# A gated encoder block on eight cores: order of transfers, products by parts, and an earlier spread of norms

## What was changed

The transfers of strips 10 and 11 are issued before the two halves of the memory, not between and behind them. The queries' swap also waits for W_lo of strip 11. In the first four strips, each block's twelve matmuls are issued by part over the four strips, and each part waits only for its own operands; strip 4 is issued in three parts of eight matmuls, of which the first two wait for W_hi alone. VectorE copies x's norms into rows before W_lo of strip 7 and 8, not behind them.

```diff
--- before.py
+++ after.py
@@ -205,13 +205,13 @@
             load(4)
             load(5)
             sp.dma_start(EARLY[:], early[:, :]).then_inc(early_loaded, 16)
-            for s in range(6, 10):
+            for s in range(6, 12):
                 load(s)
             for j in range(2):
                 part = slice(j * half, (j + 1) * half)
                 sp.dma_start(mem_x[:, part], memT[:, part]).then_inc(mem_loaded[j], 16)
-                load(10 + j)
-            for s in range(12, FF0 + 4):
+                load(12 + j)
+            for s in range(14, FF0 + 4):
                 if s == 26:
                     sp.dma_start(C[:], small[:, :]).then_inc(rest_loaded, 16)
                 load(s)
@@ -293,19 +293,35 @@
 
                 for k in range(KC):
                     j = k // 2
-                    pe.wait_ge(sig["half_lo"], k + 1)
-                    pe.wait_ge(sig["h_ready"], k + 1)
-                    for i in range(TOGETHER):
-                        w = slice((k % 2 * TOGETHER + i) * P, (k % 2 * TOGETHER + i + 1) * P)
-                        t = slice(k * TH + (HALO if i else 0), (k + 1) * TH)
-                        out = bank(i, T if i else TH)
-                        pe.matmul(out, W_hi[j][:, w], H_hi[:, t], start=k == 0, stop=False)
-                        pe.matmul(out, W_hi[j][:, w], H_lo[:, t], start=False, stop=False)
-                        last = pe.matmul(out, W_lo[j][:, w], H_hi[:, t], start=False, stop=k == KC - 1)
+                    for part, (w_of, x_of) in enumerate(((W_hi, H_hi), (W_hi, H_lo), (W_lo, H_hi))):
+                        if part == 0:
+                            pe.wait_ge(sig["half_hi"], k + 1)
+                        elif part == 1:
+                            pe.wait_ge(sig["h_ready"], k + 1)
+                        else:
+                            pe.wait_ge(sig["half_lo"], k + 1)
+                        for i in range(TOGETHER):
+                            w = slice((k % 2 * TOGETHER + i) * P, (k % 2 * TOGETHER + i + 1) * P)
+                            t = slice(k * TH + (HALO if i else 0), (k + 1) * TH)
+                            last = pe.matmul(bank(i, T if i else TH), w_of[j][:, w], x_of[:, t],
+                                             start=k == 0 and part == 0, stop=k == KC - 1 and part == 2)
                     if k % 2:
                         last.then_inc(sig["strip_done"], 1)
 
+            def strip_by_parts(s, out, src, pitch, first, width):
+
+                for part, (w_of, x_of) in enumerate(((W_hi, src[0]), (W_hi, src[1]), (W_lo, src[0]))):
+                    pe.wait_ge(sig["w_lo" if part == 2 else "w_hi"], s - HALVED + 1)
+                    for k in range(KC):
+                        t = slice(k * pitch + first, k * pitch + first + width)
+                        last = pe.matmul(out, w_of[s % W_SLOTS][:, k * P:(k + 1) * P], x_of[:, t],
+                                         start=k == 0 and part == 0, stop=k == KC - 1 and part == 2)
+                last.then_inc(sig["strip_done"], 1)
+
             def proj(s):
+                if s == Q_S:
+                    strip_by_parts(s, bank(4, T), H_both, TH, HALO, T)
+                    return
                 if s >= V_S:
                     bank_free(s)
                 at, width = (0, TH) if s == V_S else (HALO, T)
@@ -923,10 +939,9 @@
                 dve.wait_ge(sig["z_tanh"], 1)
                 dve.scalar_tensor_tensor(z_g[:], z_y[:], 1.0, z_raw[:], ALU.add, ALU.mult).then_inc(sig["z_ready"], 1)
 
-            for s in range(7, V_S + LO_AHEAD):
+            rows_of(x_rows, ST_RSTD, 3, sig["x_rstd"], sig["x_rows_ready"])
+            for s in range(7, V_S + LO_AHEAD + 1):
                 split_lo(s)
-            rows_of(x_rows, ST_RSTD, 3, sig["x_rstd"], sig["x_rows_ready"])
-            split_lo(V_S + LO_AHEAD)
             dve.wait_ge(sig["x_rstd_ready"], 1)
             evict(V_S, v_raw[:], bank(V_S % 2, TH), x_rstd_bc[:])
             def evict_tokens(s, dst, src, c):
@@ -1258,6 +1273,7 @@
             pool.wait_ge(sig["x_ms"], 1)
             power(st[:, ST_RSTD:ST_RSTD + 3], st[:, ST_MS:ST_MS + 3], 3, sig["x_rstd"])
             pool.wait_ge(sig["act_evicted"], 5)
+            pool.wait_ge(sig["w_lo"], 11 - HALVED + 1)
             swap_halves(q_rot, q_raw, sig["q_swapped"])
 
             pool.wait_ge(sig["mem_ms"], 1)
```

## The program it belongs to

```python
h = rms_norm(x, attn_norm_g)
q_a, k_a, v_a, z_b, q_m = jnp.split(h @ w_in, IN_SPLITS, axis=-1)
o_a = swa_sink_attention(rope(q_a, positions), rope(k_a, positions), v_a, swa_sinks)   # window of 2 chunks
o_b = spatial_gating(jax.nn.gelu(z_b), sgu_ln_g, sgu_ln_b, sgu_w_s, sgu_b_s)
k_m, v_m = jnp.split(rms_norm(mem, mem_norm_g) @ w_mem_kv, 2, axis=-1)
o_m = memory_cross_attention(q_m, k_m, v_m)
gates = jax.nn.sigmoid(h @ w_gate + b_gate)          # three gates per channel
merged = gates[0] * (o_a @ wb_a) + gates[1] * (o_b @ wb_b) + gates[2] * (o_m @ wb_m)
x = x + merged @ w_out
hf = rms_norm(x, ffn_norm_g)
x = x + jnp.square(jax.nn.relu(hf @ w_ff1)) @ w_ff2
return rms_norm(x, final_norm_g)
```

## The kernel as it stood

| | before |
|---|---|
| time, median of 3 runs | 378.55 us (377.61, 378.55, 394.63) |
| span of the profiled execution, slowest core | 376.4 us |
| spans of the 8 cores | 374.1 to 376.4 us |
| TensorE busy | 366.3 us (97%) |
| VectorE busy | 269.8 us (72%) |
| ScalarE busy | 211.6 us (56%) |
| GpSimd busy | 25.4 us (7%) |
| TensorE busy from 0 to 75 us | 72.00 us |
| TensorE busy from 360 to 376.4 us | 9.64 us |
| bytes moved by DMA | 68.85 MB, mean 183 GB/s |

### Its profile

How to read it: one execution, slowest core, us unless ns; L and a number is a source line. 1 busy time by engine, 2 the same in 40 slices (tenths; PEclk the granted TensorE clock), 3 DMA queues, 4 the chain that set the end, 5 groups by cost and what they waited for, 6 DMA issues and landing times.

```text
span 376.4 us, 6068 instructions; the slowest of 8 cores (374.1 to 376.4 us)
## 1 busy us (share of the span) xinstructions
PE 366.3 (97%) x2369; PEld 328.5 (87%) x2369; DVE 269.8 (72%) x407; ACT 211.6 (56%) x366; POOL 25.4 (7%) x37
## 2 busy tenths in 40 slices
PE   7999999999999999999999999999999999999992
PEld 5999999999999999998888888888888888888881
DVE  2985689988897756999978864578436774388652
ACT  4872796577656653525665944466345653465431
POOL 0050000100200002560000000000000000000000
PEclk9999999999999999999999999999999999999998
DMA  7989666565434464455686666456664557555502
GB/s 194 323 247 270 216 202 199 194 204 155 140 106 163 131 205 137 144 165 167 185 263 178 195 233 200 151 167 192 248 189 149 172 178 270 167 166 171 167 2 111
DMA packets 19500, 68.85 MB, mean 183 GB/s; under 512 B 2256, under 2 KB 2384, under 8 KB 19472
## 3 DMA queue, kind: packets, MB, share of 16 engines
q1 hardware_dynamic: 19008, 67.51, 56.6%
q0 software_dynamic: 320, 0.69, 0.7%
q10 hardware_dynamic: 144, 0.26, 0.2%
HBM read 66.72 MB, written 1.05 MB: 180 GB/s over the span
## 4 chain that ended last, share of the span: by engine, by line
PE 80%; DMA 7%; DVE 4%; issue 3%; POOL 2%; ACT 1%; SPq 1%; POOLq 0%; DVEq 0%; ACTq 0%
PE PS L464 20%; PE PS L465 10%; PE PS L234 8%; PE PS L537 7%; PE PS L536 7%; PE PS L538 7%; PE PS L235 7%; PE PS L236 7%; DMA RAW<-weights 7%; DVE W_lo L809 2%; PE PS L277 1%; SPq L204 1%; POOL z_raw L1276 1%; DVE z_raw L1135 1%; POOL z_raw L1274 1%
## 5 line engine op out<-in xcount | busy, mean ns | idle before, releaser
L809 DVE TENSOR_TENSOR W_lo<-RAW,W_hi 128x1024 fp32r<-128x1024 f32 x116 | 144.7, 1248 | 39.6 <-ACT W_hi L564 39.2
L564 ACT ACTIVATE W_hi<-RAW 128x1024 fp32r<-128x1024 f32 x116 | 122.1, 1055 | 79.7 <-PE PS L538 41.1
L464 PE MATMUL PS<-H,W_hi 128*128 128x512 f32 x256 | 90.7, 399 | 0.0
L465 PE MATMUL PS<-H,W_lo 128*128 128x256 f32 x256 | 71.9, 281 | 0.0
L234 PE MATMUL PS<-H,W_hi 128*128 128x256 f32 (+1 forms) x240 | 69.9, 291 | 0.1
L235 PE MATMUL PS<-H,W_hi 128*128 128x256 f32 (+1 forms) x240 | 68.1, 284 | 0.0
L236 PE MATMUL PS<-H,W_lo 128*128 128x256 f32 (+1 forms) x240 | 68.1, 284 | 0.0
L464 PEld LDWEIGHTS PS<-H,W_hi 128*128 128x128 f32 x256 | 48.1, 188 | 11.9
L234 PEld LDWEIGHTS PS<-H,W_hi 128*128 128x128 f32 x240 | 45.9, 191 | 3.1 <-issue 2.3
L465 PEld LDWEIGHTS PS<-H,W_lo 128*128 128x128 f32 x256 | 48.4, 189 | 0.1
L235 PEld LDWEIGHTS PS<-H,W_hi 128*128 128x128 f32 x240 | 45.9, 191 | 0.0
(11 more groups left out here) (188 smaller groups left out, 608.4 us busy)
## 6 DMA issues: line engine op xcount, KB each, us to landing
RAW<-weights SPq DMA_DIRECT2D x116, 512.0 KB, 3.7
XW<-xw SPq DMA_DIRECT2D x7, 416.0 KB, 9.1
mem_x<-memT SPq DMA_DIRECT2D x2, 512.0 KB, 11.4
yT<-G SPq DMA_DIRECT2D x3, 256.0 KB, 2.4
C<-small SPq DMA_DIRECT2D x1, 640.0 KB, 5.2
XW<-XW POOLq DMA_DIRECT2D x4, 128.0 KB, 9.9
mem_x<-gfin SPq DMA_DIRECT2D x1, 512.0 KB, 6.5
XW<-xw SPq DMA_DIRECT2D x1, 448.0 KB, 4.0
```

The costliest lines, as they stand in the source:

```text
L464: pe.matmul(out, wh, src[:, k, :, :].rearrange("p v t -> p (v t)"), start=start, stop=False)
L465: return pe.matmul(out[:, 0:T], wl, src[:, k, 0, :], start=False, stop=stop)
L564: act.activation(W_hi[s % W_SLOTS][:], RAW[s % RAW_SLOTS][:], ACT.Copy).then_inc(sig["w_hi"], 1)
L809: dve.tensor_tensor(lo[:], raw, f32(hi[:]), ALU.subtract).then_inc(sig["w_lo"], 1)
```

## A guess before measuring

The prediction took TensorE to bound the kernel, busy 366.3 us of a 376.4 us span. Its terms of 0.7, 0.3 and 0.2 us sum to 1.2 us gained; it forecast 377.1 us, range 375.6 to 378.8 us.

## Timing with the edit

The edit hardly moved the run time (-0.29%).

| | before | after |
|---|---|---|
| time, median of 7 runs each, same chip | 378.33 us | 376.96 us |
| ratio after / before | | 0.9971, 95% interval 0.9960 to 0.9983 |
| span of the profiled execution, slowest core | 376.4 us | 375.6 us |
| TensorE busy, slowest core | 366.3 us | 366.0 us |
| TensorE busy from 0 to 75 us, core 6 | 72.00 us | 73.38 us |

The kernel became faster by 0.29%, that is 1.1 us (378.33 x 0.0029). Both kernels had single runs near 393 us, which the ratio leaves out.

What follows compares the result with a forecast made beforehand.

Steps and rivals of the forecast that it cites:

- the sum: Idle pieces of TensorE in the first 50 us: 0.7, 0.3 and 0.2 us, together 1.2 us gained.
- The first two terms: First strips: second block starts on W_hi without W_lo, at most 0.7 us; fifth strip likewise need not wait, 0.3 us.
- Behind that, TensorE is full until the last stretch, so the gain should reach the end.: After the first 50 us TensorE has no idle time to speak of, so the 1.2 us should reach the end.
- The third term: First memory product waited 0.2 us for the memory's low part; with strips ten and eleven transferred first, 0.2 us is gained.
- The later swap of the queries: Queries' swap, issued at 25.14 us before, moves later; claimed off TensorE's path, long before the gates use the queries; no gain counted.
- The norms of x: Spreading of x's norms, moved by the change; claimed to be work off TensorE's path; no gain counted.
- The rival: Query swap held to about 40 us lands late; VectorE starves TensorE some 3 us; 381.3 us; no chance of its own given.

## Review

### Why the prediction was right in its total and wrong in its split

The prediction forecast 377.1 us, within 2%; the kernel takes 376.96 us, 1.1 us less than before (ratio 0.9971, 0.9960 to 0.9983), where 1.2 us were summed: 1.0 from taking products by parts, 0.2 from the order of transfers. The 377.1 us do not follow from that sum, as 1.2 us off the 378.55 us measured before the forecast is 377.35 us; the sum is what is judged here.

The main cause of the gain is the order: strip 11 and the memory come to ScalarE and VectorE in time, and TensorE no longer waits for them. By "the order" is meant both that strips 10 and 11 are transferred before the memory and that GpSimd's swap of the queries waits for W_lo of strip 11. With the order of the transfers and the swap's wait undone and all else kept, the ratio to the kernel before was 0.9992 (0.9982 to 1.0003); 0.8 of the 1.1 us are gone (378.33 x 0.0021). With the order and the early norms alone, without the parts, it was 0.9978 (0.9969 to 0.9987), 0.8 us faster than before. The parts put TensorE ahead by 1 us, and that lead is kept only with the order; the parts alone gave 0.9995 (0.9986 to 1.0005). The same shows in the spans of all eight cores, averaged over the runs behind each ratio: 375.85 us before, 375.53 us with the parts alone, 375.57 us with the order and the norms without the parts. With the parts and either half of the order they were 374.69 and 374.91 us, for 375.94 us before beside them. So on the average core each of the two alone gave 0.3 us, and both together 1.0 to 1.25 us; on the slowest core, which sets the time, the order gave more by itself, 0.8 us, as it removes the waits of the late cores.

*The first two terms, 0.7 us for the second block and 0.3 us for the fifth strip, for starting on W_hi.* The mechanism was right, and the lead has the size that was summed. TensorE started the sum of squares behind the fifth strip at 22.3 us on average of six kernels that hold the parts (medians of eight cores from 21.94 to 22.47), and at 23.3 us on average of two without them (23.05 and 23.55): 1.0 us. The two without them differ by 0.5 us although their first strips are the same instructions, so the 1.0 is good to about that.

*"Behind that, TensorE is full until the last stretch, so the gain should reach the end."* This step failed as it stood. TensorE was full in the profile before because the next late arrival, strip 11, was on the median core just not late enough to show: ScalarE began to round it at 38.98 us, where 39.2 was needed. With the parts alone it was as late as before (39.20 us), TensorE came for it sooner, and five cores waited there or at the memory behind it instead of three; the gate strips began at 56.97 us, where they had begun at 56.86. The prediction did expect the order to protect the lead, and it does (33.32 us with the change), but it priced the protection at 0.2 us and the lead at 1.0.

*The third term, 0.2 us for the order.* This is the term that was mis-sized: 0.8 us measured, whether the order is taken from the whole change (0.9992 against 0.9971) or put in without the parts (0.9978 against 1). It was read from one bracket of one core. Even without any lead, three cores waited there before the change, and the first memory product of core 6 began 22.61 us behind its sum of squares and not 22.22, which is 0.4 us and not 0.2. And VectorE works in order, so that it stayed late behind a late strip 11. On the three cores that had waited, TensorE took 6.02 to 6.05 us from the first gate strip to the first scores, 6.64 us from there to the memory's sum of squares, and 73.34 or 73.35 us from there to the branches. On the two cores whose strip 11 came earliest (35.90 and 36.86 us) it took 5.85, 6.5 and 73.25 us, 0.4 us less in all; the other three lie between, with 0.2 us more than those two. From the sum of squares to the last row of TensorE the slowest core took 346.36 us before, and 345.68 us with the order and the norms but without the parts.

*The later swap of the queries, "off TensorE's path".* Its own instructions were, but not what it did to the transfers. The prediction credited the order of the transfers alone; the runs show the swap's wait to be its equal. With the memory's transfers first again and the swap held, the kernel took 377.17 us, a ratio of 0.9948 (0.9934 to 0.9962); with the strips first and the swap early 377.21 us, 0.9954 (0.9941 to 0.9966); with neither 378.53 us, 0.9992. Either brings strip 11 in before it is needed (36.9 and 35.6 us, for 39.1 with neither).

*The norms of x, whose copy into rows was moved ahead and called "off TensorE's path".* The lead made them part of it: TensorE came to the spreading before the rows and waited 0.72 us on core 2, the slowest core after the change, and 0.32 us on core 0. With the copy put back behind strip 7 five cores waited, up to 1.39 us, but the ratio was 0.9965 (0.9953 to 0.9978), which shows no worth of this item. The time by itself, 377.57 us against 376.96 us, would leave it up to 0.6 us, so its worth stays open.

*The sum.* The terms as measured, 1.0 and 0.8 us, make 1.8 us; the change's own ratio shows 1.1. The waits found in its profile and not foreseen are those for the rows, and at 116 us those for probabilities that VectorE had just scaled, 0.68 us on core 4 and 0.23 us on core 2; the waits at 116 us appear in no other kernel's profile. And the 1.1 us itself may be low: the kernels with the parts and half of the order gained 1.7 and 2.0 us on theirs, more than the whole change, but in absolute time they took 377.21 and 377.17 us against its 376.96 us. The difference lies in the kernel before, 378.33 us beside the change and 378.88 us beside them. So the agreement of 1.2 with 1.1 is partly luck. What the parts add to the rest is known roughly: 0.3 us by the change's ratio against 0.9978, 0.5 to 1.1 us by those of the three other kernels that hold the parts and at least half of the order (0.9965, 0.9954, 0.9948).

*The rival, that the held swap lands so late that VectorE starves TensorE, 381.3 us.* It did not come: on core 6 the swap left at 36.70 us and VectorE used it at 53.62 us; a swap's transfer landed in a median of 6.9 us after its issue, where it had taken 9.9 us.

### What to carry to other kernels

An idle piece removed early is only a lead; follow it to the next thing that arrives by its own clock, here a transfer, and work out by when that must be ready once the engine comes sooner. What has to be earlier can be made so in more than one way: undoing one part alone may cost nothing while undoing it with its twin costs the gain, so undo them together before calling either of them idle. And where the time is that of the slowest of eight cores, read each wait on all of them: 0.2 us on one core stood for 0.8 us in the time.

### What the runs showed of the hardware that was not expected

The queues are not separate where it counts. Strip 11 travels on SyncE's queue and the swap, 512 KB in four transfers, on GpSimd's; holding the swap back, with the memory still first, let strip 11 be rounded at 36.9 us and not 39.1. Moving the two memory transfers (1 MB, on the same queue) alone gave 35.6 us, and both together 33.3 us. The shares of 2.2 and 3.5 us add up to the 5.8 us. By the Trainium skill, page "DMA: Bandwidth & Descriptors", section "Issuing engines are not separate DMA queues", transfers run on the same 16 DMA engines and interleave, whichever engine issued them; these traces agree.

GpSimd's power of x's norms took 0.88 us on all eight cores before the change and up to 1.48 us after it. The timelines of VectorE and GpSimd on core 2 after the change:

```profile
24.01 1.23 DVE L825 TENSOR_TENSOR W_lo<-RAW,W_hi 128x1024 fp32r<-128x1024 f32 x1 [2.35 <-ACT W_hi L580]
25.16 0.16 DVE L879 TENSOR_SCALAR neg_sink<-XW 128x4 f32<-128x4 f32 x1
26.02 0.55 DVE L830 COPY x_rows<-st 128x384 f32<-128x384 f32 x1 [0.70 <-POOL st L1259]
```

```profile
24.51 1.47 POOL L1259 TENSOR_TENSOR st<-st,mh 128x3 f32<-128x3 f32 x1 [1.42 <-ACT st L583]
```

W_lo ends at 25.24 and the power at 25.98, 0.74 us later. It is the same on core 6 (24.76 and 25.51), and with the norms' copy put back late on cores 2 (24.62 and 25.36) and 4 (25.77 and 26.51), whenever the power had begun. Before the change VectorE ran nothing beside the power on seven cores, and on the eighth only the last 0.02 us of another instruction. The power's end thus hangs on the end of the subtraction that was under way when the power began. One that begins later does not hold it: on core 2 with the copy put back late, the first subtraction ended at 24.62 us, the next ran from 24.78 to 26.00 us, and the power ended at 25.36 us. By the Trainium skill, page "SBUF — State Buffer", section "Who interferes with whom", a VectorE instruction with two SBUF inputs contends with a GpSimd instruction that reads SBUF; these rows agree for the subtraction already under way, with a power up to 0.6 us longer, which stood right in the path to the 0.72 us on core 2. No kernel was run to take the subtraction away from beside the power.

What stays open is why strip 6, on the same place in the queue in every kernel, was rounded between 21.1 and 23.8 us from core to core and profile to profile. It starts the chain that ends in the rows of x's norms, so it bears on which cores wait there.

Open as well is a stretch from some 173 to 201 us in which products run on 0.5 us longer on some cores than on others, with no wait shown. From the branches to the last row TensorE took 226.15 to 226.17 us on cores 2, 4 and 6 before and on core 2 after the change, and 225.6 to 226.0 us on the others. It is on the slowest core of both profiles, so the comparison does not hang on it, but it is half the size of the gain and can decide which core is the slowest.
